# Joint attention: an older job's transposes move between the two heads' score products

## What was changed

In turns 2 to 31 the first lot of job j - 2 is transposed after the scores of map 0 and before those of map 1 of job j. In turns 32 and 33, which have no scores, the lot stays where it was. Nothing else differs.

```diff
                         mm.then_inc(a_s, 1)
+                        if b == 0 and j > 1:
+                            turn_lot(j - 2, TURNS[j - 2][0])
                 if j > 1:
                     first = TURNS[j - 2][0]
                     if j == ATT_JOBS + 1:
                         head_sums(2)
-                    turn_lot(j - 2, first)
+                    if j >= ATT_JOBS:
+                        turn_lot(j - 2, first)
                     if 0 < first < 17:
                         add_lot(first - 1)
                     elif first:
```

## What the kernel has to compute

```python
def diff_attention(q, k, v, lam, lam_init, subln_g):        # 4 heads, two score maps each
    s = jnp.einsum('bqhid,bkhid->bhiqk', q, k) * (HEAD_DIM ** -0.5)
    p = jax.nn.softmax(s.astype(jnp.float32), axis=-1)
    attn = (p[:, :, 0] - lam * p[:, :, 1]).astype(v.dtype)
    o = jnp.einsum('bhqk,bkhe->bqhe', attn, v)
    ...

def gqa_attention(q, k, v):                                 # 8 query heads, 2 key heads
    ...
    s = jnp.einsum('bqgrd,bkgd->bgrqk', q, k) * (HEAD_DIM ** -0.5)
    p = jax.nn.softmax(s.astype(jnp.float32), axis=-1).astype(v.dtype)
    o = jnp.einsum('bgrqk,bkgd->bqgrd', p, v)
    ...
```

## Baseline

| what | value |
|---|---|
| time, median of 3 runs | 2641.78 us (2638.95 to 2645.93) |
| profiled execution, its own time | 2636.15 us |
| profiled execution, span | 2634.3 us |
| PE busy | 2558.3 us, 97% |
| DVE busy | 1591.4 us, 60% |
| ACT busy | 1048.6 us, 40% |
| chain that ended last: PE | 78% of the span |
| chain: L2931, L2873, L2885 | 2%, 1%, 1% of the span |
| jobs 0 to 15, first score product to that of job 16 | 1497.1 to 1562.4 us |
| jobs 16 to 31, first score product to the start of the last | 1562.4 to 1638.6 us |
| 1497 to 1572 us: PE, DVE, ACT busy | 71.83, 64.04, 49.62 of 75.00 us |
| 1572 to 1650 us: PE, DVE, ACT busy | 75.77, 48.10, 50.54 of 78.00 us |
| granted PE clock in both stretches | 1.00 |

### Its profile

One profiled execution on the slowest core, in us unless ns is written; L12 is line 12 of the kernel. 1 busy time (PEld: TensorE's weight loads), 2 busy tenths in 40 slices (PEclk: granted clock), 3 DMA queues, 4 the chain that ended last, 5 costly groups with the idle time before them and its releaser, 6 DMA issues.

```text
span 2634.3 us, 37918 instructions
## 1 busy us (share of the span) xinstructions
PE 2558.3 (97%) x13134; PEld 2105.2 (80%) x13134; DVE 1591.4 (60%) x2459; ACT 1048.6 (40%) x1662; POOL 258.2 (10%) x187
## 2 busy tenths in 40 slices
PE   7999999999999999999989999999999999999997
PEld 6887788888787878888878776788888888888886
DVE  6763665556668866555665786555555665644445
ACT  5333532223348853222353266553223422523333
POOL 2320100000220010000030100310000401300002
PEclk9999999999999999999999999999999999999999
DMA  3221334444320023444432100234444243322222
GB/s 133 72 86 56 115 138 150 143 150 138 141 80 25 26 101 139 150 140 150 142 126 74 41 1 1 80 112 143 144 143 144 92 145 114 104 103 96 96 96 80
DMA packets 79338, 277.48 MB, mean 105 GB/s; under 512 B 8448, under 2 KB 11904, under 8 KB 78720
## 3 DMA queue, kind: packets, MB, share of 16 engines
q1 hardware_dynamic: 58560, 205.55, 22.4%
q10 hardware_dynamic: 20672, 70.51, 7.7%
HBM read 273.92 MB, written 2.10 MB: 105 GB/s over the span
## 4 chain that ended last, share of the span: by engine, by line
PE 78%; DVE 6%; ACT 2%; issue 1%; DMA 1%; POOL 0%; DVEq 0%; ACTq 0%; SPq 0%
PE banks L2362 64%; PE banks L2931 2%; PE banks L2406 2%; PE banks L2767 2%; DVE w_lo L1396 1%; PE banks L2805 1%; PE banks L2873 1%; PE banks L2782 1%; DMA w_raw<-weights 1%; PE banks L2885 1%; PE banks L2902 1%; ACT w_hi L679 0%; DVE norm_y L2072 0%; DVE more_w_lo L1402 0%; PE banks L2800 0%
## 5 line engine op out<-in xcount | busy, mean ns | idle before, releaser
L679 ACT ACTIVATE w_hi<-w_raw 128x1024 fp32r<-128x1024 f32 x367 | 386.5, 1053 | 632.0 <-PE banks L2362 517.2
L2362 PE MATMUL banks<-h_hi,w_hi 128*128 128x512 f32 x1600 | 627.8, 392 | 1.4 <-DVE w_lo L1396 1.0
L2362 PE MATMUL banks<-h_hi,w_lo 128*128 128x512 f32 x1600 | 622.9, 389 | 0.0
L2362 PE MATMUL banks<-h_lo,w_hi 128*128 128x512 f32 x1600 | 622.7, 389 | 0.0
L1396 DVE TENSOR_TENSOR w_lo<-w_raw,w_hi 128x1024 fp32r<-128x1024 f32 x367 | 481.6, 1312 | 103.8 <-ACT w_hi L679 87.9
L2362 PE MATMUL banks<-g_hi,w_hi 128*128 128x512 f32 (+1 forms) x1108 | 427.0, 385 | 9.4 <-DVE w_lo L1396 8.3
L2362 PE MATMUL banks<-g_lo,w_hi 128*128 128x512 f32 (+1 forms) x1108 | 422.8, 382 | 0.0
L2362 PE MATMUL banks<-g_hi,w_lo 128*128 128x512 f32 (+1 forms) x1108 | 422.8, 382 | 0.0
L2362 PEld LDWEIGHTS banks<-h_hi,w_hi 128*128 128x128 f32 x1600 | 300.4, 188 | 67.4 <-issue 2.8
L2362 PEld LDWEIGHTS banks<-h_lo,w_hi 128*128 128x128 f32 x1600 | 300.4, 188 | 62.9 <-issue 1.7
L2362 PEld LDWEIGHTS banks<-h_hi,w_lo 128*128 128x128 f32 x1600 | 300.4, 188 | 62.9
(11 more groups left out here) (405 smaller groups left out, 3301.6 us busy)
## 6 DMA issues: line engine op xcount, KB each, us to landing
w_raw<-weights SPq DMA_DIRECT2D x384, 512.0 KB, 3.2
ada_raw<-ada ACTq DMA_DIRECT2D x112, 512.0 KB, 3.2
nsa_bias<-nsa_bias ACTq DMA_DIRECT2D x6, 512.0 KB, 3.7
x<-x SPq DMA_DIRECT2D x4, 512.0 KB, 7.0
out<-x SPq DMA_DIRECT2D x8, 256.0 KB, 2.1
mix_cum<-ret_tab ACTq DMA_DIRECT2D x1, 1024.0 KB, 4.8
rows_c<-c_rows ACTq DMA_DIRECT2D x1, 1024.0 KB, 5.6
nsa_w<-cmp_w ACTq DMA_DIRECT2D x1, 1024.0 KB, 6.2
```

The costliest lines, as they stand in the source:

```text
L679: act.activation(w_hi[s][:], w_raw[s][:], ACT.Copy).then_inc(w_hi_done, 1)
L2362: mm = pe.matmul(bank, w[s][:, k, :], m[:, k, :], start=(n == 0 and a == 0), stop=(n == kts - 1 and a == 2))
```

## Timing with the edit

The edit cost 1.4% of the run time.

The changed kernel takes 2677.98 us (median, 2674.16 to 2681.32) against 2640.36 us before (2636.88 to 2645.93): ratio 1.0142, 95% interval 1.013 to 1.0154. It is slower by 37.6 us.

The account below looks back on a forecast made before the run. PE was taken to bound the attention loop; about 8 us more in the second half and 13 us in the first, together about 21 us, all on the path, gave 2663 us, range 2648 to 2674.

Parts of the forecast that it names:

- Direction: Attention loop: parting the maps' scores loses their cover, about 21 us, all on the path; slower by over 0.3%, chance 0.80.
- each alone should take about 1.2 us: Scores on PE: without the cover of the other map's scores, each map's scores cost about 1.2 us in every job.
- the 5.5 forecast: Second-half job on PE: 1.2 + 0.81 + 1.2 + 1.46 + 0.81, about 5.5 us, 0.5 more in 16 jobs, 8 us.
- 13 were forecast: First half: 5.0 to 5.1 us a job against 4.15, over 14 jobs about 13 us more.
- The loop through the combination: First half: lot awaits DVE's combination, map 1 scores stand behind the lot; 5.0 to 5.1 us a job against 4.15.
- The way to faster: Between the maps' scores: lot fills second map's wait for its exponential, saving 11 us, 2631 us; faster by over 0.3%, chance 0.09.

## Review

### Why the prediction was wrong in size and right in direction

**Main cause.** The scores of the two maps lie on different row halves of PE, and adjacent they overlap. The lot, the six transposes of an older job, between them ends that: 1.48 us for each map, 2.97 together, against 1.64 to 2.36 adjacent. With both maps taken from the same rows and nothing moved, the pair took 2.77 us and the kernel was 26.5 us slower. One added 128x128 transpose between the maps made it 42.1 us slower; the same transpose in front of them changed nothing (ratio 0.9996). In the changed kernel's trace the lost overlap, with 0.19 us more for the value product in the first half, makes each steady turn 1.0 to 1.15 us longer, 14 x 1.15 + 16 x 1.01 = 32 us of the 37.6.

**Direction.** The prediction said that parting the maps loses their overlap in every turn and that nothing behind the loop gives it back, 21 us in all. The mechanism held. The time, 37.6 us more, lies 4 us beyond the range. Of the 16.6 us that the forecast lacked, the mis-sized scores below account for 11, which alone would have ended at its upper bound; the other 5 to 6 answer in the trace to turns 2 and 3, which grew by 8.5 us where the steady loss is 2.3, and for which the forecast had no term of their own.

**The term that was mis-sized: "each alone should take about 1.2 us".** It was half of the 2.36 us of a pair whose second map is held up. But that pair still overlaps partly: without any overlap an adjacent pair took 2.77 us. The measured value is 1.48 us for one map. In the second half this makes 6.04 us a turn instead of the 5.5 forecast, 16 us instead of 8; with the change in turns 16 to 31 alone the kernel was 16.7 us slower. In the first half 1.15 us more in each of 14 turns make 16 us, where 13 were forecast. The Trainium skill, "TensorE: Matmul & The Clock Gate", in "Part 3: Packing small matmuls — row/col tiling", says that matmuls on different row groups run at the same time and that a packed group takes little more than one of them. This trace agrees: 1.64 us for two, 1.48 for one. Read that way, the 1.64 was the row for one map's cost; the 2.36 was not.

**The loop through the combination.** The prediction put the first half's turn at 5.0 to 5.1 us by a new loop: DVE's combination, then the lot, then the map 1 scores. A turn took 5.31 us, and PE's own work is that: 1.48 + 0.81 + 1.49 + 1.53. The loop was almost as long. The lot's weight loads began 0.11 us after the combination ended (1527.98 to 1528.09), where 0.05 had been enough the one time that PE did wait for it (1513.65 to 1513.70), so the loop by itself would have taken about 5.25 us, an estimate from these rows. It added nothing beyond PE's own work except once, in turn 3, when PE waited 2.1 us. Nor is it needed for most of the loss: with one transpose of 0.26 us between the maps, and no scores behind the combination, a turn took 5.37 us, 5.11 without that transpose, against 4.15 before.

**What was left out.** The value product costs 1.53 us right behind the first half's scores and 1.34 behind a lot, 0.19 more in each of 14 turns, 2.7 us; these are in the 16 us of the first half. (Without them the loop of 5.25 us would have been the longer, so the two count once.) And from turn 2 on PE had half its clock for 17 us in one trace of the changed kernel and 20.5 in another. Turns 2 and 3 took 16.8 us against 8.3 before. With one transpose between the maps, and full clock throughout, they took 9.45 us (1505.96 to 1515.41). So clock and the wait cost about 7 us in that trace. Traces of kernels that leave the lot of these turns where it was show 0 (before), 3.4 (one transpose in front), 6.8 (twice) and 13.7 us (both maps from the same rows) at half clock there, with no wait for the combination. Whether parting the maps in the first turns lengthens the stretch in most executions stays open, since each trace is one draw and the kernel with one transpose between had none.

**The way to faster** was that the lot fills the map 1 scores' wait for their exponential. It does fill it, but that wait had cost at most 0.72 us in a turn, 2.36 against 1.64, and filling it gave up an overlap worth more.

### What to carry to other kernels

Two products on different row halves of PE are a pair: keep them adjacent, and put full-height work in front of or behind both. Here the pair of a steady turn took at most 2.36 us with a wait in it and 2.97 with work in it. Work of 64 rows between the two was not run. PE's busy share shows nothing of it, 97% before and after: compare the start-to-start time of the pair with that of one product alone.

### What the runs showed of the hardware

- The scores of two maps, 64 rows by 768 keys each: 1.64 us for both on different row halves, 1.48 for one, 2.77 for both on the same rows.
- A single full-height 128x128 transpose costs 0.11 us in front of a pair and 0.26 between its halves, where it also ends the overlap.
- The granted clock can fall from 2.4 to 1.2 GHz after the sparse first turns, with waits of 1.2 to 1.3 us between the scores. It is not bound to one order of the instructions: the kernel before and the one with a transpose between the maps kept 1.00 in the attention loop, the one with the change in turns 16 to 31 alone fell for 6.8 us, though its first 16 turns are those of the kernel before, and the one with both maps from the same rows for 13.7. With the change from turn 5 on it fell again 90 us later, behind a wait of 0.91 us, where two traces with the same order did not. The Trainium skill, "TensorE: Matmul & The Clock Gate", "Part 1: The HAM clock gate", likewise says that the same kernel differs from run to run in how many matmuls run at the low clock.
